# Attention scores of the full pieces in 64x64 tiles of the array

### Which function is being tuned?

```python
def sliding_window_gqa(q, k, v, q_norm_g, k_norm_g, sinks, rel_bias, w_o):
    ...
    s = jnp.einsum("bnqhgd,bnkhd->bnhgqk", qb, kw).astype(jnp.float32)
    s = s * (1.0 / math.sqrt(HEAD_DIM))
    ...
    dist = qi + BLOCK - kj                                     # (BLK, 2BLK)
    in_win = (dist >= 0) & (dist < WINDOW)
    ...
    p = jnp.exp(s - m)
    p = p / (jnp.sum(p, axis=-1, keepdims=True) + jnp.exp(sink - m))
    o = jnp.einsum("bnhgqk,bnkhd->bnqhgd", p.astype(vw.dtype), vw)
    return o.reshape(B, S, Q_W) @ w_o
```

### Which lines change?

The full pieces are cut in two along their keys: where a matmul took 128 keys, two now take 64 each and write the two halves of the same bank's partitions. A group is then twelve matmuls of 64x64 in place of four of 64x128 and four of 64x64; in the first block of the sequence it is six in place of two and two. Nothing else differs, the cost given to the scheduler included.

```diff
                 for hf in range(lo, 2):
                     for i in range(2):
-                        out.append((ps[:, bs.banks[i], 256 * hf:256 * hf + 256], kn.t[64 * i:64 * i + 64, p, keys[hf], :],
-                                    qn.t[64 * i:64 * i + 64, 4 * p:4 * p + 4, q0 + 64 * hf:q0 + 64 * hf + 64], True, True))
+                        for r in range(2):
+                            out.append((ps[64 * r:64 * r + 64, bs.banks[i], 256 * hf:256 * hf + 256],
+                                        kn.t[64 * i:64 * i + 64, p, keys[hf], 64 * r:64 * r + 64],
+                                        qn.t[64 * i:64 * i + 64, 4 * p:4 * p + 4, q0 + 64 * hf:q0 + 64 * hf + 64], True, True))
                 for i in range(2):
                     for r in rows:
                         out.append((ps[64 * r:64 * r + 64, bs.banks[2 + i], 0:256],
```

### Where does the old version spend its time?

The page is one execution under the profiler, slowest core; times in us unless marked ns, Lnnn a source line. Parts: engine busy times, 40 slices in busy tenths (PEclk is TensorE's granted clock), DMA queues, the critical chain, the costliest instruction groups (busy, mean ns, idle before and its releaser), DMA issues.

```text
span 3025.8 us, 43181 instructions; the slowest of 8 cores (3010.8 to 3025.8 us)
## 1 busy us (share of the span) xinstructions
PE 2960.6 (98%) x15416; PEld 1365.8 (45%) x15416; DVE 1243.8 (41%) x1828; ACT 812.8 (27%) x1488; POOL 692.5 (23%) x721
## 2 busy tenths in 40 slices
PE   6999999999999999999899999999999999999998
PEld 3444444444444445454444444434444444444443
DVE  4333345433335223846545555544323333223333
ACT  4111123211113222414665565542211111111110
POOL 2100012100003435184264444553000000000000
PEclk9999999999999999999999999999999999999999
DMA  7514149513137677967925555589342148231102
GB/s 181 85 31 70 33 105 248 110 22 60 22 91 207 148 162 176 217 131 219 205 59 149 145 152 153 157 228 220 128 86 42 22 76 237 71 63 35 18 1 111
DMA packets 330158, 353.66 MB, mean 117 GB/s; under 512 B 228320, under 2 KB 230368, under 8 KB 329952
## 3 DMA queue, kind: packets, MB, share of 16 engines
q1 hardware_dynamic: 294816, 252.30, 29.1%
q0 software_dynamic: 35136, 98.62, 19.8%
HBM read 294.27 MB, written 117.44 MB: 136 GB/s over the span
## 4 chain that ended last, share of the span: by engine, by line
PE 86%; DMA 5%; DVE 3%; SPq 3%; issue 2%; ACT 1%; POOL 0%; DVEq 0%; ACTq 0%; POOLq 0%
PE ps L480 86%; SPq L516 1%; DMA zsh<-z_s 1%; SPq L513 1%; DMA z_s<-zfm 1%; DVE bst L828 1%; DMA x<-x 1%; DMA xM<-x 1%; DVE y L836 1%; DVE y L838 1%; DMA sig_s<-tfB 0%; ACT et L501 0%; DVE zfm L770 0%; DMA wup<-w1u 0%; DMA x<-xM 0%
## 5 line engine op out<-in xcount | busy, mean ns | idle before, releaser
L480 PE MATMUL ps<-hA,wup 128*128 128x512 bf16 x5632 | 1227.3, 380 | 3.5 <-ACT hA L501 3.5
L480 PEld LDWEIGHTS ps<-hA,wup 128*128 128x128 bf16 x5632 | 551.2, 98 | 669.6 <-issue 8.7
L644 DVE TENSOR_TENSOR hid<-ps,tfA 128x512 bf16<-128x512 f32 x346 | 239.2, 691 | 894.8 <-PE ps L480 876.6
L480 PE MATMUL ps<-wdn,hid 128*128 128x512 bf16 x2768 | 604.9, 379 | 0.0
L501 ACT ACTIVATE tfA<-ps 128x512 f32<-128x512 f32 x352 | 209.8, 597 | 1442.1 <-PE ps L480 1442.1
L658 DVE SCALAR_TENSOR_TENSOR x<-ps,x 128x512 f32<-128x512 f32 x512 | 351.8, 691 | 230.1 <-PE ps L480 229.8
L480 PEld LDWEIGHTS ps<-wdn,hid 128*128 128x128 bf16 x2768 | 270.9, 98 | 326.5
L480 PE MATMUL ps<-hB,wG 128*128 128x512 bf16 x1024 | 229.2, 379 | 0.1
L480 PE MATMUL ps<-hB,wS 128*128 128x512 bf16 x1024 | 224.0, 379 | 0.0
L501 ACT ACTIVATE tfB<-ps 128x512 f32<-128x512 f32 x192 | 112.1, 596 | 312.2 <-PE ps L480 267.4
L973 POOL TENSOR_TENSOR pt<-et,EB 128x512 bf16<-128x512 bf16 (+1 forms) x128 | 147.0, 1169 | 196.4 <-ACT et L501 196.1
(11 more groups left out here) (80 smaller groups left out, 1899.2 us busy)
## 6 DMA issues: line engine op xcount, KB each, us to landing
x<-x SPq DMA_DIRECT2D x96, 512.0 KB, 6.9
sig_s<-tfB SPq DMA_DIRECT2D x128, 256.0 KB, 4.6
sg<-sig_s SPq DMA_DIRECT2D x128, 256.0 KB, 3.4
wup<-w1u POOLq DMA_DIRECT2D x44, 512.0 KB, 6.8
wup<-w2u POOLq DMA_DIRECT2D x44, 512.0 KB, 6.5
xM<-x SPq DMA_DIRECT2D x32, 512.0 KB, 5.7
x<-xM SPq DMA_DIRECT2D x32, 512.0 KB, 4.4
out<-x SPq DMA_DIRECT2D x32, 512.0 KB, 3.0
```

Of the source, the lines that this page charges most:

```text
L480: inst = e.matmul(o, l, r, start=st, stop=sp)
L644: dve(lambda e, v=PS(bb), tf=tf, hv=hv: e.tensor_tensor(out=hv.ap, in0=v.ap, in1=tf.t[:], op=ALU.mult), [PS(bb), tf.v()], [hv], T)
```

### How long did it take before?

| | before |
|---|---|
| median of three runs | 3030.97 us |
| profiled execution, its own time | 3027.36 us |
| its span in the profile, slowest core | 3025.8 us |
| spans of the 8 cores | 3010.8 to 3025.8 us |
| TensorE busy | 2960.6 us (98%), 15416 matmuls |
| weight loads busy | 1365.8 us (45%) |
| VectorE, ScalarE, GpSimd busy | 41%, 27%, 23% |
| chain that ended last, share of TensorE | 86% |

### What was predicted before the run?

TensorE was taken to bound the mixing stage. Saving 0.07 to 0.10 us in each of 64 score groups gave 4.5 to 6.4 us, some lost near the stage's ends: forecast 3026 us, between 3020.5 and 3031.5.

### What happened to the run time?

Run time stayed within half a per cent, down by 0.2%.

The changed kernel took 3025.36 us (median of 12 runs), the kernel before 3029.62 us in the runs beside it; the ratio is 0.998 with a 95% interval from 0.9971 to 0.9989, which is 3.3 to 8.8 us faster, about 6 us.

What follows compares the result with a forecast made beforehand.

Steps and rivals of the forecast that it cites:

- the saving of a group: Score group on TensorE in the mixing stage: 0.46 to 0.49 us instead of 0.56, 0.07 to 0.10 us less per group.
- the one change of tiling inside it: Inside a score group: rounds stay at three, so the change can remove only one change of tiling, a step of roughly 0.10 us.
- 64 groups: Score groups counted as 8 tiles, 4 blocks and 2 head pairs; the saving over them was put at 4.5 to 6.4 us.
- the stage's ends: Mixing stage, where TensorE idles only near the ends, 79.78 of 90 us busy at the start; some saving is lost there.
- the middle round: Second of three 64x64 rounds in a changed score group: estimated 0.11 to 0.14 us, the last round less a step.
- the last, with the step back: Last 64x64 round plus the return to whole-array matmuls: 0.21 us, read from the attention-value group.
- The way it could have ended slower: Four more weight loads per score group cannot hide: 0.72 us instead of 0.56, 3041 us; slower by over 0.2% had chance 0.07.
- That the path is TensorE's: Mixing stage: TensorE sets the pace, busy 99.71 of 100 us mid-stage, so a score group's cost lies almost wholly on the path.

### Why was the prediction right?

The forecast was 3026 us, and the kernel took 3025.36; the reasoning held, with the saving of a group sized a little small (0.07 to 0.10 us against 0.10 to 0.11 measured). That the two times lie so close is in part luck: the forecast took about 5 us off a median of 3030.97, while the kernel before stood at 3029.62 in the runs beside the changed one, and the measured gain, 3.3 to 8.8 us, is too wide to tell 4.5 from 6.4.

**What the change removes.** A round is what runs abreast on the array: two matmuls of 64x128 or four of 64x64, each over 256 columns. The prediction said that a score group keeps three rounds and loses the one change of tiling inside it, from 64x128 to 64x64. Shown: the time from a group's first matmul to the next group's fell from 0.56 to 0.45 us. Putting the 64x64 round between the two full ones, which adds a change and nothing else, raised it to 0.66 us; making everything 64x128, which takes the change away and adds a round, gave 0.54 us; six rounds took 0.79 us in one tiling and 1.11 us with three changes inside. So a change of tiling costs 0.10 to 0.11 us and a round of either shape 0.11. **The main cause of the gain is the one change of tiling that each score group no longer makes: 0.10 to 0.11 us times 62 whole groups, about 6.5 us, against a measured 6 us (3.3 to 8.8).** (The prediction counted 64 groups; two of them, in the first block, are half as large.) As it said, some of this is lost near the stage's ends: on the core profiled after the change 50 of the 62 groups ran without a wait. From the first to the last score matmul the mean of the eight cores fell by 3.7 us in the profiled executions, from 573.4 to 569.7 (after the change the cores differ by 11 us among themselves).

The Trainium skill, "TensorEngine Tiling (Array Packing)", section Tiling Modes, says that changing the tiling mode, not just the tile, drains TensorE. This case agrees that the mode is what counts, and puts a number on it, 0.10 us. The trace of before puts most of it ahead of the first load of the new tiling: that load starts 0.20 us after the last round of the old one, 0.09 us more than a round takes, and in the trace its matmul starts with it. What holds the load back, a drain or another reason, no run told apart.

**What the middle round costs.** The prediction gave the first round 0.14 us, the middle one 0.11 to 0.14 and the last, with the step back, 0.21, so 0.46 to 0.49 for a group. In the trace of after the rounds start at 1511.83, 1511.96 and 1512.07 and the next work at 1512.28: 0.13, 0.11 and 0.21. The middle round was at its low end, as six rounds against three also show (0.34 us for three), and the first 0.01 us shorter. Against the middle of the prediction's range the group was some 0.02 us shorter, about 1.5 us over the kernel.

**What it left out.** On the profiled core eight groups follow straight on a 64x64 round of the matmuls of probabilities with values, five of them without a wait. There a second change of tiling went, 0.21 to 0.11 us, which adds about half a microsecond to the whole.

**The way it could have ended slower**, four more weight loads per group that do not hide, did not come: issuing the changed group twice, with twelve more matmuls and twelve more loads, took 0.34 us more a group, 0.11 a round, where the prediction had reckoned 0.24 for a round whose loads do not hide.

**That the path is TensorE's.** It held in the middle of the stage (99.6 of 100 us busy after). It does not hold as a rule for the whole kernel: with the changed group issued twice, 24 matmuls a group where before has eight and 14 us more of TensorE's time, the kernel was only 1.0004 times as long (-4 to +6 us). There the granted clock stayed up where before it had fallen (1.00 in place of 0.83 over 30 us near the stage's start), and by the mean granted clock of the cores this gave about half of it back. It is not a cause of this change's gain: the same 30 us stood at 0.83 before and after it.

### What carries over to other kernels?

Count the changes of tiling along TensorE's order, not only columns and instructions: more and smaller matmuls in one tiling can be cheaper than fewer in two. Set groups of one tiling next to each other, since the step between two of them is then saved as well. And where TensorE waits and its clock falls, work added or taken away need not show at its own size: read the granted clock of both kernels before you compare their times.

### What did the runs show of the hardware?

Four 64x64 matmuls of 256 columns, each with a load of its own, keep a pace of 0.11 us a round over six rounds, the same as two of 64x128. A change between 64x128 and 64x64 costs 0.10 us in either direction, and about 0.09 us of it pass before the first weight load of the new tiling starts. Not expected: 24 score matmuls in place of eight in each of 62 groups, about 14 us at TensorE's pace, lengthened the mean core by 6.1 us, while the mean granted clock rose from 0.9937 to 0.9960.
